# The first six weight units of FFN 1 multiplied together, k-tile by k-tile

### What does this kernel compute?

```python
def half_swiglu(x, norm_g, w_in, w_out):
    h = rmsnorm(x, norm_g)
    gate, up = jnp.split(h @ w_in, 2, axis=-1)
    return x + 0.5 * ((jax.nn.silu(gate) * up) @ w_out)
...
x = half_swiglu(x, norm_ffn1, w_ffn1_in, w_ffn1_out)   # x (512, 1024), w_in (1024, 5632), w_out (2816, 1024)
```

### What does the change do?

The first six units are laid out in memory by k-tile (`w_open`, 128x768 each) instead of by unit. They are loaded in turn with the k-tiles of x, which now come one by one; ScalarE takes each k-tile's high part and VectorE its low part, into space that FFN 1's hidden values use later. TensorE multiplies all six units by k-tile 0, then all six by k-tile 1, and so on, into six banks; only for the last k-tile are they finished one after the other. The norm's matmul goes ahead of that last k-tile, and its scratch for the squares moves to one own bank and the norm bank. Units 6 to 9 are loaded and split during this, and from unit 6 on the order is as before.

```diff
+OPEN = 6
...
-        i = RING + count[1] % OWN_BANKS if own else count[0] % RING
-        count[own] += 1
+        if b < OPEN:
+            i = b
+        else:
+            i = RING + count[1] % OWN_BANKS if own else count[0] % RING
+            count[own] += 1
...
-FIRST, WARM = 5, 6
+FIRST, WARM = OPEN + WPARTS, 6
...
-RAW_SLOT = slots({0: RAW, **dict(zip(U_GROW, RAW_GROWN))})
-PART_SLOT = slots({0: WPARTS, U_LATE: WPARTS_LATE}, NATIVE)
+OPENING = set(range(OPEN))
+RAW_SLOT = slots({0: RAW, **dict(zip(U_GROW, RAW_GROWN))}, OPENING)
+PART_SLOT = slots({0: WPARTS, U_LATE: WPARTS_LATE}, NATIVE | OPENING)
+SPLIT_RANK = [sum(v not in NATIVE for v in range(OPEN, u + 1)) for u in range(N_UNITS)]
...
-    return 2 <= u < U_LATE or (U_LATE <= u < U_F2I and "." not in MIX_UNITS[u - U_MIX])
+    return u < U_LATE or (U_LATE <= u < U_F2I and "." not in MIX_UNITS[u - U_MIX])
...
+        tile, chunk = T * 4, OPEN * P * 4
+        spare = [Region(HID + 2 * tile, (KF - 2) * tile), Region(HID + (KF + 2) * tile, (KF - 2) * tile)]
+        def opening(name, dt):
+            found = []
+            for k in range(KD):
+                region = next(g for g in spare if g.at + chunk <= g.end)
+                found.append(region.place(f"{name}{k}", [P, OPEN * P], dt))
+            return found
+        oraw, oH, oL = opening("oraw", F32), opening("oH", F32R), opening("oL", F32R)
...
-        sqs = banks[RING:RING + 2]
+        sqs = (banks[RING + 1], norm_bank), banks[RING:RING + 2]
...
-            def load_x(i):
-                sp.dma_start(xT[:, 2 * i:2 * i + 2, :], x_in[:, 2 * i:2 * i + 2, :]).then_inc(s_x[i], 16)
+            def load_x(k):
+                sp.dma_start(xT[:, k, :], x_in[:, k, :]).then_inc(s_x[k], 16)
+            first = 2 * P
             sp.dma_start(vec[:, :], vectors).then_inc(s_vec, 16)
-            sp.dma_start(raw[0][:, 0:UC // 2], w_f1i[0][:, 0:UC // 2]).then_inc(s_half_raw, 16)
+            sp.dma_start(oraw[0][:, 0:first], w_open[0][:, 0:first]).then_inc(s_open_first, 16)
             load_x(0)
-            sp.dma_start(raw[0][:, UC // 2:UC], w_f1i[0][:, UC // 2:UC]).then_inc(s_raw[0], 16)
-            load(1)
-            for i in range(1, KD // 2):
-                load_x(i)
-            for u in range(2, N_UNITS):
+            sp.dma_start(oraw[0][:, first:], w_open[0][:, first:]).then_inc(s_open[0], 16)
+            for k in range(1, KD):
+                load_x(k)
+                sp.dma_start(oraw[k][:, :], w_open[k]).then_inc(s_open[k], 16)
+            for u in range(OPEN, N_UNITS):
...
-                    mm(norm_bank[:, :], fs[:, 0:P], fs[:, :])
+                    m = mm(norm_bank[:, :], fs[:, 0:P], fs[:, :])
+                m.then_inc(s_warmed, 1)
+                def part(w, u, k):
+                    return w[k][:, u * P:(u + 1) * P]
                 def high(u, k):
-                    pe.wait_ge(s_high, k + 1)
-                    if k < KD // 2 and u == 0:
-                        pe.wait_ge(s_half_high, 1)
-                    else:
-                        pe.wait_ge(s_wH, SPLIT_RANK[u])
-                    mm(banks[u][:, :], parts(u)[0][:, k * P:(k + 1) * P], hH[:, k], start=(k == 0), stop=False)
+                    mm(banks[BANK[u]][:, :], part(oH, u, k), hH[:, k], start=(k == 0), stop=False)
                 def low_of_x(u, k):
-                    pe.wait_ge(s_h, k + 1)
-                    m = mm(banks[u][:, :], parts(u)[0][:, k * P:(k + 1) * P], hL[:, k], start=False,
-                           stop=(u == 0 and k == KD - 1))
-                    if u == 0 and k == KD - 1:
-                        m.then_inc(s_unit, 1)
-                def low_of_w(u, k):
-                    if k < KD // 2 and u == 0:
-                        pe.wait_ge(s_half_low, 1)
-                    else:
-                        pe.wait_ge(*parted(u))
-                    m = mm(banks[u][:, :], parts(u)[1][:, k * P:(k + 1) * P], hH[:, k], start=False,
-                           stop=(u == 1 and k == KD - 1))
-                    if u == 1 and k == KD - 1:
-                        m.then_inc(s_unit, 1)
-                for k in range(2):
-                    high(0, k)
-                for k in range(2):
-                    low_of_w(0, k)
-                for k in range(2):
-                    low_of_x(0, k)
-                for k in range(2):
-                    high(1, k)
-                for k in range(2):
-                    low_of_x(1, k)
-                for pair in range(2, KD, 2):
-                    for k in range(pair, pair + 2):
-                        for u in range(2):
+                    mm(banks[BANK[u]][:, :], part(oH, u, k), hL[:, k], start=False, stop=False)
+                def low_of_w(u, k, stop=False):
+                    return mm(banks[BANK[u]][:, :], part(oL, u, k), hH[:, k], start=False, stop=stop)
+                for k in range(KD - 1):
+                    for first, last, turn in ((0, 2, 1), (2, OPEN, 2)) if k == 0 else ((0, OPEN, k + 2),):
+                        pe.wait_ge(s_open_high, turn)
+                        pe.wait_ge(s_high, k + 1)
+                        for u in range(first, last):
                             high(u, k)
-                    for k in range(pair, pair + 2):
-                        low_of_w(0, k)
-                        low_of_w(1, k - 2)
-                    for k in range(pair, pair + 2):
-                        for u in range(2):
+                        pe.wait_ge(s_open_low, turn)
+                        for u in range(first, last):
+                            low_of_w(u, k)
+                        pe.wait_ge(s_h, k + 1)
+                        for u in range(first, last):
                             low_of_x(u, k)
-                for k in range(KD - 2, KD):
-                    low_of_w(1, k)
+                k = KD - 1
+                pe.wait_ge(s_open_high, KD + 1)
+                pe.wait_ge(s_open_low, KD + 1)
+                pe.wait_ge(s_h, KD)
+                pe.wait_ge(s_const, 16)
+                norm(0)
+                for u in range(OPEN):
+                    high(u, k)
+                    low_of_x(u, k)
+                    low_of_w(u, k, stop=True).then_inc(s_unit, 1)
             for kind, name, units, b in STEPS:
                 if kind == "F1I":
                     if name == (0, 0):
                         first_blocks()
-                    elif name != (0, 1):
+                    elif units[0] >= OPEN:
                         full_block(b, units, hH, hL)
-                    if name == (1, 0):
-                        pe.wait_ge(s_const, 16)
-                        norm(0)
...
             act.preload_act_table_set("natural_log_exp_and_others")
-            act.wait_ge(s_half_raw, 16)
-            act.activation(wH[0][:, 0:UC // 2], raw[0][:, 0:UC // 2], ACT.Copy).then_inc(s_half_high, 1)
+            def open_high(k, cols):
+                act.activation(oH[k][:, cols], oraw[k][:, cols], ACT.Copy).then_inc(s_open_high, 1)
+            act.wait_ge(s_open_first, 16)
+            open_high(0, slice(0, 2 * P))
             act.wait_ge(s_vec, 16)
             for k in range(KD):
-                act.wait_ge(s_x[k // 2], 16)
+                act.wait_ge(s_x[k], 16)
                 act.activation(hH[:, k], xT[:, k], ACT.Copy, scale=vec[:, G_FFN1 + k:G_FFN1 + k + 1]
                                ).then_inc(s_high, 1)
-                if k == 1:
-                    act.wait_ge(*arrived(0))
-                    act.activation(wH[0][:, UC // 2:UC], raw[0][:, UC // 2:UC], ACT.Copy).then_inc(s_wH, 1)
-                    split(1)
+                act.wait_ge(s_open[k], 16)
+                open_high(k, slice(0 if k else 2 * P, OPEN * P))
             act.dma_start(tab[:, :], table).then_inc(s_const, 16)
-            for u in range(2, FIRST - 1):
-                split(u)
+            act.wait_ge(s_warmed, 1)
             for k in range(KD):
                 square(0, k)
-            split(FIRST - 1)
+            for u in range(OPEN, FIRST):
+                split(u)
...
+            def open_low(k, cols, turn):
+                dve.wait_ge(s_open_high, turn)
+                dve.tensor_tensor(oL[k][:, cols], oraw[k][:, cols], oH[k][:, cols].bitcast(F32), ALU.subtract
+                                  ).then_inc(s_open_low, 1)
+            open_low(0, slice(0, 2 * P), 1)
             for k in range(KD):
-                if k == 2:
-                    dve.wait_ge(s_wH, SPLIT_RANK[0])
-                    dve.tensor_tensor(wL[0][:, UC // 2:UC], raw[0][:, UC // 2:UC], wH[0][:, UC // 2:UC].bitcast(F32),
-                                      ALU.subtract).then_inc(s_low_dve, 1)
-                    low(1)
                 dve.wait_ge(s_high, k + 1)
                 dve.scalar_tensor_tensor(out=hL[:, k], in0=xT[:, k], scalar=vec[:, G_FFN1 + k:G_FFN1 + k + 1],
                                          in1=hH[:, k].bitcast(F32), op0=ALU.mult, op1=ALU.subtract
```

(57 more changed lines are left out.)

### What does the profiler show before the change?

How to read it: one execution, slowest core, us unless ns; L and a number is a source line. 1 busy time by engine, 2 the same in 40 slices (tenths; PEclk the granted TensorE clock), 3 DMA queues, 4 the chain that set the end, 5 groups by cost and what they waited for, 6 DMA issues and landing times.

```text
span 714.3 us, 7920 instructions; the slowest of 8 cores (704.8 to 714.3 us)
## 1 busy us (share of the span) xinstructions
PE 697.2 (98%) x2967; PEld 514.7 (72%) x2967; DVE 391.9 (55%) x608; ACT 248.8 (35%) x319; POOL 235.6 (33%) x103
## 2 busy tenths in 40 slices
PE   7999999999999999999999989999999999999996
PEld 4788888888888888888887757677776655565564
DVE  4495645546455461111213755877644577788795
ACT  4622222222222223221223143433322344655574
POOL 0465444444445434344344344444532000000000
PEclk9999999999999999999999999999999999999999
DMA  8524322223232233333322453554656299999992
GB/s 239 183 88 121 117 88 89 88 89 114 90 91 90 81 98 90 89 100 89 92 89 89 131 177 118 168 177 142 236 179 230 91 316 333 334 324 347 313 347 114
DMA packets 33045, 113.98 MB, mean 160 GB/s; under 512 B 4336, under 2 KB 4944, under 8 KB 33008
## 3 DMA queue, kind: packets, MB, share of 16 engines
q1 hardware_dynamic: 31072, 110.66, 48.2%
q10 hardware_dynamic: 1936, 2.82, 1.1%
HBM read 112.38 MB, written 1.18 MB: 159 GB/s over the span
## 4 chain that ended last, share of the span: by engine, by line
PE 83%; DMA 10%; DVE 3%; ACT 1%; issue 1%; SPq 0%; POOL 0%; ACTq 0%; DVEq 0%
PE bank L643 81%; DMA raw<-f 7%; DMA xT<-x 1%; DVE wL L1197 1%; DMA raw<-mix 1%; DMA kst_s<-ck_t 1%; ACT wH L1002 0%; PE bank L724 0%; PE bank L920 0%; DVE kst_s L1188 0%; POOL wL L637 0%; PE bank L889 0%; PE bank L881 0%; PE norm_bank L643 0%; DVE hidt L1345 0%
## 5 line engine op out<-in xcount | busy, mean ns | idle before, releaser
L637 POOL TENSOR_TENSOR wL<-raw,wH 128x1024 fp32r<-128x1024 f32 (+1 forms) x97 | 233.1, 2409 | 305.3 <-ACT wH L1002 305.2
L1002 ACT ACTIVATE wH<-raw 128x1024 fp32r<-128x1024 f32 (+1 forms) x166 | 172.6, 1047 | 218.1 <-PE bank L643 126.5
L643 PE MATMUL bank<-hH,wH 128*128 128x512 f32 (+2 forms) x472 | 188.8, 404 | 5.6 <-POOL wL L637 2.9
L643 PE MATMUL bank<-hL,wH 128*128 128x512 f32 (+2 forms) x472 | 185.4, 397 | 0.0
L643 PE MATMUL bank<-hH,wL 128*128 128x512 f32 (+1 forms) x464 | 181.6, 396 | 0.0
L643 PEld LDWEIGHTS bank<-hH,wH 128*128 128x128 f32 (+1 forms) x472 | 89.6, 190 | 30.7 <-issue 6.6
L643 PEld LDWEIGHTS bank<-hL,wH 128*128 128x128 f32 (+1 forms) x472 | 90.2, 191 | 22.3 <-issue 1.2
L643 PEld LDWEIGHTS bank<-hH,wL 128*128 128x128 f32 x464 | 88.5, 191 | 20.9
L1197 DVE TENSOR_TENSOR wL<-raw,wH 128x1024 fp32r<-128x1024 f32 x69 | 82.5, 1223 | 16.9 <-ACT wH L1002 15.6
L643 PE MATMUL bank<-wH,hO 128*96 128x512 f32 x204 | 69.6, 422 | 0.5 <-DVE hO L1363 0.3
L643 PE MATMUL bank<-hidL,wH 128*128 128x512 f32 x176 | 69.8, 396 | 0.0
(11 more groups left out here) (259 smaller groups left out, 664.3 us busy)
## 6 DMA issues: line engine op xcount, KB each, us to landing
raw<-mix SPq DMA_DIRECT2D x74, 512.0 KB, 5.6
raw<-f SPq DMA_DIRECT2D x66, 512.0 KB, 18.0
raw<-f1i SPq DMA_DIRECT2D x43, 512.0 KB, 3.7
raw<-f1o SPq DMA_DIRECT2D x16, 448.0 KB, 3.3
raw<-f1o SPq DMA_DIRECT2D x8, 512.0 KB, 3.6
xT<-x SPq DMA_DIRECT2D x4, 512.0 KB, 10.6
tab<-table ACTq DMA_DIRECT2D x1, 674.5 KB, 8.5
raw<-f1i SPq DMA_DIRECT2D x2, 256.0 KB, 4.1
```

The source lines that it names most:

```text
L637: pool.tensor_tensor(low[:, 0:n], raw[RAW_SLOT[u][0]][:, 0:n], high[:, 0:n].bitcast(F32), ALU.subtract).then_inc(s_low_pool, 1)
L643: return pe.matmul(out, lhsT, rhs, start=start, stop=stop, skip_group_check=True)
L1002: act.activation(wH[s][:, 0:n], raw[RAW_SLOT[u][0]][:, 0:n], ACT.Copy).then_inc(s_wH, 1)
```

### How fast was the old version?

| What | Value |
|---|---|
| Time, median of 3 runs (lowest to highest) | 714.97 us (713.43 to 715.62) |
| Profiled execution: span of its slowest core, core 5 | 714.3 us |
| Spans of the eight cores in that execution | 704.8 to 714.3 us |
| TensorE matmuls busy | 697.2 us (98%), 2967 matmuls |
| VectorE, ScalarE, GpSimd busy | 391.9, 248.8, 235.6 us |
| Chain of waits: TensorE, DMA, VectorE | 83%, 10%, 3% |
| Moved by DMA | 113.98 MB, mean 160 GB/s |

### Faster or slower?

New time over old: 0.9946, so faster.

| | before | changed |
|---|---|---|
| Time, median (lowest to highest) | 713.98 us (713.11 to 715.62), 5 runs | 709.98 us (709.23 to 711.49), 5 runs |
| Ratio changed / before, 95% interval | | 0.9946 (0.993 to 0.9961) |
| Profiled execution: time, span of the slowest core | 714.3 us, core 5 (span) | 709.23 us, 707.4 us, core 6 |
| Spans of the eight cores | 704.8 to 714.3 us | 702.8 to 707.4 us |

The change makes the kernel 4.0 us faster, 0.54%.

What follows compares the result with a forecast made beforehand. TensorE bounds the opening once fed: start at 8.12 us, 33.7 us of matmuls, 0.65 for the norm, perhaps 0.5 of waits, ending near 43.0 instead of 47.6. That 4.6 us gain underlies the forecast of 710.6 us, range 707.0 to 715.0.

Steps and rivals of the forecast that it cites:

- TensorE starts at 8.12 us, behind the zeros: Opening: TensorE starts at 8.12 us as before, since the multiplications of zeros still run to there.
- 144 matmuls at 0.234 us: Opening, six units: 144 matmuls at the earlier pace of 0.234 us take 33.7 us on TensorE.
- the 0.5 us allowed for early waits: Opening: perhaps 0.5 us of early TensorE waits, added to the matmuls and the norm's 0.65 us.
- Transfers and splits stay ahead from k-tile 1 on: Opening: a k-tile has 4.2 us of matmuls and needs 640 KB, 2.0 us at 331 GB/s, so supply stays ahead.
- With no idle time the clock should stay up: Opening: without idle time TensorE's granted clock should not fall; before, it fell to 0.66 from 15 to 20 us.
- A core without the dip to half clock gains some 2 us less: Opening: cores whose clock did not fall before gain some 2 us less than the 4.6 us forecast.
- The forecast's sum of 4.6 us: Opening: six units end near 43.0 us instead of near 47.6 us, 4.6 us less.
- The handover holds: Handover to unit 6: first bank read 2.6 us after the norm's matmul began; unit 6 wants it 4.8 us after.
- The way to no gain named in the forecast: Late k-tile 1 or 2, TensorE idle and clock falling, unit 10 late: gives back 2 + 2 + 2 us, ending at 716 us.
- The part about unit 10: Third part of the way to no gain: unit 10, split behind the delayed tanh, comes late; gives back 2 us.

### Why was the prediction right?

The forecast was 710.6 us, 707.0 to 715.0, faster; measured were 709.98 us and, in a later set of runs of the same kernel, 709.28 us, against 713.98 and 713.79 us before.

The main cause is the one forecast: TensorE no longer stops while x and the first weights arrive. Two halves are needed for it, pieces in the order of use and enough work in each, and each alone, as it was built, gave nothing. With the change as it is, but all of x asked for ahead of the weights' k-tiles, TensorE stood 2.4 to 3.9 us for the second k-tile, then ran at half clock for about 3 us on six cores and 7 on two (granted clock 0.83 and 0.66 from 15 to 25 us), and the kernel took 713.6 us (before 713.8). With loads and matmuls by k-tile but for two units only, a k-tile gave 1.4 us of work; four cores stood for a k-tile, all eight stood 1.4 to 2.4 us for unit 2's low part from GpSimd, and it took 713.9 us (before 713.5). So there it was the next unit's split, more than the arrivals, that the short opening did not cover; without that wait it would, by an estimate, bring 1.5 us of the 3.9 that six units bring at the moment when VectorE reads the tenth output block. With four units and the norm's matmul out of the way it took 711.1 us (before 713.0), with six 709.3 (before 713.8).

The gain in terms, means of eight cores up to the moment when VectorE reads unit 9, the tenth output block, 69.2 us before and 65.3 in a second profiled execution of the changed kernel, with all cores at full clock there, 3.9 us apart. Before, 72 matmuls lay between the first and the norm's, in 19.7 us; at 0.2345 us they need 16.9, so 2.8 us were waits and half clock. After, 144 matmuls go at 0.2267 instead of 0.2345 us: 1.1 us, and why they do is open. The first matmul comes at 8.7 instead of 9.1 us: 0.3. Some 0.3 us went to first matmuls at a slower pace. The rest of the kernel keeps the lead: 4.0 and 4.5 us in the kernel's time in the two sets, and 4.0 us in the mean span of a core in the second (704.5 against 708.5).

That the forecast came within 0.6 us of the kernel's time is in part luck. It was made from core 5, the slowest before, and that core gained 5.7 us at unit 9 and 11.5 us over its span, since later falls of its granted clock did not come again (0.94 before and 1.00 after, from 385 to 440 us). The slowest after is another one, core 6, with a clock of 0.81 to 0.85 from 15 to 30 us and 0.97 from 385 to 440.

Step by step:

- "TensorE starts at 8.12 us, behind the zeros": it was 8.5 to 9.1 us on the eight cores (7.8 to 9.3 in the second execution). The 8.12 was read on the core that starts earliest before; over the eight cores the first matmul came at 8.15 to 10.31 us there. The zeros go from half to full pace at another moment on each core, between 4.8 and 7.5 us in either trace. And the zeros are not alone there: with two of them instead of six, five cores still started at 8.5 to 9.0 us, since x's first k-tile landed only then, and the time stayed at 709.96 us.
- "144 matmuls at 0.234 us": the step that missed in size. They took 0.227 us, in either order within the k-tile, while unit 6 and on kept 0.234. On the core that the forecast used the six units ended at 42.1 us where 43.0 were forecast: 0.6 us later at the start, 1.0 us less in the matmuls, and the 0.5 us allowed for early waits not needed.
- "Transfers and splits stay ahead from k-tile 1 on": held. The rate was 242 to 350 GB/s from 9 to 15 us by core, where 331 was assumed; a k-tile of 640 KB in 1.9 to 2.7 us is still well under its 4.1 us of matmuls.
- "With no idle time the clock should stay up": held on six cores in the first profile and on all eight in the second. On two cores it went to 0.81 with no idle time ahead, which went with 2 us; the forecast had no such case.
- "A core without the dip to half clock gains some 2 us less": seven of the eight cores had no such dip before, and it was 1.5 to 2.5 less (3.2 to 4.2 us on the five others at full clock, 5.7 on the one with the dip). The forecast's sum of 4.6 us was made for the core with the dip, and was 1.1 us short there.
- "The handover holds": the first bank was read 2.61 us after the norm's matmul, unit 6 wanted it at 4.7; from its first matmul to past 60 us TensorE waited for nothing, on all eight cores.
- The way to no gain named in the forecast (a late k-tile 1, then the low clock) did not occur, but its first two parts are what happened when all of x was asked for first; they gave back 4.3 us (713.6 against 709.3), where the forecast had 6 for three parts. The part about unit 10 was not seen in any run.

### What carries over to other kernels?

At a cold start, compare the work that a transferred piece gives with the time that it takes to arrive: one stationary input that all blocks share is best spent on as many accumulators as it takes for a piece's matmuls to outlast the next piece's arrival (here 4.1 us against 1.9 to 2.7), and the pieces have to be asked for in the order of use. What comes right behind the opening (the next unit's split, the norm's sum) needs cover too: the same four-unit opening took 714.1 us (before 713.8) with the norm's matmul ahead of the last k-tile, where it waited 1.8 to 5.0 us, and 711.1 us (before 713.0) with it later. Before shortening a warm-up, see when the first data land on the slowest core.

### What did the runs show of the hardware?

- A third level of the clock: 0.81 on cores 6 and 7 from about 16 to 32 us, at unbroken work, and on four cores in the execution with matmuls unit by unit, on both dies (cores 2, 3, 6 and 7; cores 0 to 3 are one die, 4 to 7 the other). In the first set of runs these two cores had 0.983 to 0.990 over the span in five of five executions, in a later set of the same kernel 0.995 to 1.000 in three. The Trainium skill, "TensorE: Matmul & The Clock Gate", Part 1, section "Seeing it yourself", tells of a peak-current limiter that takes a die with three busy cores to 13/16 of the clock. The level agrees, 0.81. In these two profiles it was not a whole die: cores 4 and 5 stayed at 1.00 beside 6 and 7, and cores 0 and 1 beside 2 and 3. And all eight cores worked without a break in the opening at 1.00 in the second execution of the changed kernel.
- The same kind of matmul, 128x128 by 128x512 in float32 rounded parts, came every 0.2267 us from the opening's weight tiles and every 0.2345 us from the usual ones, with the change of pace at the very matmul where unit 6 begins. The order within the k-tile is not the reason. Whether the place of the tiles is, or something else in how the later units are run, was not tried.
- The first 256 KB of x, asked for at 1.64 us, reached ScalarE at 5.0 to 5.9 us on some cores and 7.6 to 8.3 us on the others, in three executions, with none between, and not always on the same cores.
